# Load orders, a split weight load and a norm in parts, in a two-sequence encoder layer

## The chip, the cores and the metric

The kernel runs on 8 cores of one Trainium2 chip. Each core computes two of the 16 sequences by itself; the cores exchange nothing. The metric is the device time in microseconds of the slowest core. A core has five instruction queues that run independently and meet in semaphores: TensorE (PE, matmuls), VectorE (DVE), ScalarE (ACT), GpSimd (POOL) and SyncE (SP, which here only issues DMAs).

## The reference

For each sequence `x` (2048 tokens of 1024 numbers) and its 256 memory tokens `mem`:

```python
n1 = rmsnorm(h, g_mix)                       # h = x
q, k, v, u, gates = split(n1 @ w_in)         # 512, 128, 128, 512, 2048 wide
q, k = rope(rmsnorm(q)), rope(rmsnorm(k))    # 8 query heads, 2 key heads of 64
a = attention(q, k, v) @ w_attn_up           # over all 2048 tokens
p = (pool(u) @ pool_w * pool_scale) @ w_pool_up
h += (sigmoid(g_a) * a + sigmoid(g_p) * p) @ w_out
n2, mn = rmsnorm(h, g_cross), rmsnorm(mem, g_mem)
h += cross_attention(n2 @ w_xq, mn @ w_xkv) @ w_xo      # 4 heads of 256
n3 = rmsnorm(h, g_ffn)
h += relu(n3 @ w_ff1)**2 @ w_ff2             # 4096 wide
out = rmsnorm(h, g_final)
```

## The kernel before, in words

Activations lie transposed (channels on the 128 partitions, tokens along the free side). A sequence `s` is worked off in four blocks `tb` of 512 tokens (`block`, line 850). A block runs, in this order: eight gate pieces (`gates`, `sig`, `ups`, lines 856 to 891), the output projection, the cross-attention (the list `CROSS`, line 784), and the feed-forward layer in two halves `p_` (lines 1030 to 1061), each 128 matmuls with the first matrix (called F1 below) and 128 with the second (F2). Results are scaled by the final norm and written by `final` (line 1065) after the block's end, inside the next block's gates. In front of the second sequence's blocks stands `head(1)` (line 1099): 16 tiles `u_tile` of 8 matmuls each for the pooling branch, with the norm of the memory tokens (`mem_norm`, line 710: squares on ACT and POOL, sums on PE, then eight multiplications on DVE) ahead of tile 8, and then `mem_stage`, the memory's keys and values.

Beside this foreground runs a second stream of work, written as Python generators: the attention of the next block (`attn_gen`, line 631; 32 steps of 8 matmuls and 2 exponentials, and after each 8 steps a `finish`, line 679, which sums, inverts by Ln and Exp on ACT and multiplies on DVE), the next queries (`q_gen`), keys and values (`p1_kv`) and the first norm of the next sequence (`norm_gen`). What decides where a background step stands in the program is `pump` (line 252): the foreground pays one unit per 512-column matmul, and a generator is advanced once the units that it asked for with `yield` are paid. Work given to `later(units, fn)` is emitted the same way, in a list that is served from its front only. So all order is fixed when the program is built; on the chip each engine runs its own instructions in that order. What a generator has not done when a block needs it, `drain_bg` (line 234) emits in one go: the attention at line 898, between the third gate piece and the first `ups`.

Buffers that matter here: `h`, the residual rows of a block, loaded by `load_h` (line 841) after the last block's output has been written from it; `xs`, a half of 256 tokens of the next sequence, loaded by `load_half`, normalised into `n1`; `cs`, the rotary tables of 512 tokens, loaded by `next_rope`; `wbg`, 4096 columns that hold either the query weights (`P_Q`) or, in columns 0 to 2047, the key and value weights (`P_KV`). `wbg` is filled by DMAs of the POOL queue, which convert from float32; the weights of the foreground (four slots of `wbuf`) come by the SP queue, one load emitted at each `release`. PSUM has eight banks; the foreground of the feed-forward layer and of `head` rotates through three (`FEW`, line 324).

In the last feed-forward layer of the first sequence the background is `last_rows(0)` (line 1123) and then the attention of the second sequence's block 0, paced at 17 units a step (line 1149):

```python
for k in norm_gen(s + 1, (6, 7)):
    yield {"load": 40, "squares": 12}.get(k, 6)
mem_load(s + 1)
for c in p1_kv((3,), 12, gbank):
    yield c
load_bg(P_Q)
yield 40
for c in q_gen(0, 9, gbank, (RS,)):
    yield c
```

Of the kernel before, what the change touches and what calls it, by code (L numbers as in the profile page):

```python
# [142 lines left out]
P_KV, P_U, P_Q = 0, 1, 2  # L143
# [13 lines left out]
def plen(pid):  # L157
    return PLEN.get(pid, PW)


def build_core(n_seq=2):
# [4 lines left out]
    wst = nc.dram_tensor("wst", [NPIECE, 128, PW], F32, kind="ExternalInput").ap()  # L166
# [8 lines left out]
    S = Sched()  # L175
    st = ExitStack()
    with st:
        def sb(name, shape, dt):
            return st.enter_context(nc.sbuf_tensor(name, shape, dt))
# [33 lines left out]
        wbg = sb("wbg", [128, PW], BF16)  # L213
        ps = st.enter_context(nc.psum_tensor("ps", [128, 8, 512], F32))

        def PS(b):
            return ("ps", b)
# [23 lines left out]
        def later(units, fn):  # L241
            delayed.append([units, fn])
# [29 lines left out]
        def mm(out, lhsT, rhs, start, stop, reads, writes, units=1.0):  # L272
            pump(units)
            S.op("pe", lambda e: e.matmul(out, lhsT=lhsT, rhs=rhs, start=start, stop=stop), reads, writes)  # L274
# [5 lines left out]
        def act(out, in_, func, reads, writes, bias=None, scale=None, accum=None):  # L280
            kw = {}
            if bias is not None:
                kw["bias"] = bias
            if scale is not None:
                kw["scale"] = scale
            if accum is not None:
                kw["accum_out"] = accum
            S.op("act", lambda e: e.activation(out=out, in_=in_, func=func, **kw), reads, writes)  # L288
# [38 lines left out]
        def mbank():  # L327
            for _ in range(len(mset[0])):
                b = mset[0][nextrot("m", len(mset[0]))]
                if b not in S.live:  # L330
                    S.live.add(b)
                    return b
            raise AssertionError("no bank whose result has been read")
# [52 lines left out]
        def flat(keys):  # L386
            return [k for g in keys for k in g]

        def sq256(x, xk, split):
            act(SQb[:, 0:split, :], x[:, 0:split, :], AF.Square, flat(xk[0:split // 2]), [("SQb", 0)])  # L390
            tt("pool", SQb[:, split:8, :], x[:, split:8, :], x[:, split:8, :], ALU.mult, flat(xk[split // 2:4]), [("SQb", 1)])

        def stat256(bank, pr, split):
            for kc in range(8):
                mm(ps[:, bank, 0:256], ones_bf[:], SQb[:, kc, :], kc == 0, kc == 7,
                   [("SQb", 0 if kc < split else 1), "ones"], [PS(bank)], units=0.5)
            act(PR[:, pr, :], ps[:, bank, 0:256], AF.Ln, [PS(bank)], [("PR", pr)], bias=EPS, scale=1.0 / 1024.0)
            act(PR[:, pr, :], PR[:, pr, :], AF.Exp, [("PR", pr)], [("PR", pr)], scale=-0.5)

        def apply256(x, xk, gcol, pr, out_fn, n_dve=8):  # L400
            for kc in range(n_dve):
                o, ok = out_fn(kc)
                stt(o, x[:, kc, :], vec[:, gcol + kc:gcol + kc + 1], PR[:, pr, :], ALU.mult, ALU.mult,
                    xk[kc // 2] + [("PR", pr), "vec"], [ok])
            for kc in range(n_dve, 8):
                o, ok = out_fn(kc)
                act(x[:, kc, :], x[:, kc, :], AF.Copy, xk[kc // 2] + ["vec"], xk[kc // 2],
                    scale=vec[:, gcol + kc:gcol + kc + 1])
                tt("pool", o, x[:, kc, :], PR[:, pr, :], ALU.mult, xk[kc // 2] + [("PR", pr)], [ok])


        RS = dict(t=(Fb[:, 0, :], Fb[:, 1, :], Fb[:, 2, :]), tk=(("Fb", 0), ("Fb", 1), ("Fb", 2)),
                  sq=PT[:, 0, 0, :], sqk=("PT", 0), cs=cs[:], csk=["cs"], q="cs")
# [4 lines left out]
        def rope_mm(wcol, wkey, w, tb, b, R=RS):  # L418
            for kc in range(8):
                mm(ps[:, b, :], w[:, wcol + kc * 128: wcol + (kc + 1) * 128], n1[:, kc, tb * 512:tb * 512 + 512],  # L420
                   kc == 0, kc == 7, [wkey] + n1k(tb, kc), [PS(b)])
            act(R["sq"], ps[:, b, :], AF.Square, [PS(b)], [R["sqk"]])
            S.live.add(b)
# [14 lines left out]
        def load_rope(tb, R=RS):  # L438
            S.dma("sp", lambda e: e.dma_start(out=R["cs"], in_=rope_d[tb].rearrange("p (a t) -> p a t", t=512)),
                  R["q"], writes=R["csk"])  # L440
# [4 lines left out]
        def next_rope():  # L445

            if ropes["loaded"] + 1 < len(rope_seq):
                ropes["loaded"] += 1
                load_rope(rope_seq[ropes["loaded"]])
# [4 lines left out]

        def load_bg(pid):
            n = plen(pid)
            S.dma("pool", lambda e: e.dma_start(out=wbg[:, 0:n], in_=wst[pid][:, 0:n]), "wbg", writes=["wbg"])


        XSK = [[("xs", k)] for k in range(4)]  # L460
# [5 lines left out]
        XB1 = [(xs[:], XSK, "xs")]  # L466

        def load_half(s, i, bufs):
            x, xk, key = bufs[i % len(bufs)]
            S.dma("sp", lambda e: e.dma_start(out=x, in_=xH[s, i].rearrange("p (kc t) -> p kc t", t=256)),  # L470
                  key, writes=flat(xk))

        def n1_out(i):
            return lambda kc: (n1[:, kc, i * 256:(i + 1) * 256], ("n1", i, kc))

        def n1k(tb, kc):
            return [("n1", 2 * tb, kc), ("n1", 2 * tb + 1, kc)]

        def norm_gen(s, halves, ready=False):
            for n, i in enumerate(halves):  # L480
                if n or not ready:
                    load_half(s, i, XB1)
                    yield "load"
                sq256(xs[:], XSK, 4)
                yield "squares"
                stat256(mbank(), 0, 4)
                yield "sums"
                apply256(xs[:], XSK, C_GMIX, 0, n1_out(i))
                yield "rows"
# [104 lines left out]
        def p1_kv(tbs, c, bank):  # L594
            for tb in tbs:
                use_rope(tb)
                b = kv_mm(tb, bank)
                yield c
                kv_rest(tb, b, bank)
                next_rope()  # L600
                yield c
# [5 lines left out]
            copy(eng, utok[:, kt, :], ps[:, b, :], [PS(b)], [("ut", kt)])  # L607


        def q_gen(tb, c, bank, scratch):  # L610
            use_rope(tb)
            for ch in range(4):
                R = scratch[ch % len(scratch)]
                b = bank()
                rope_mm(ch * 1024, "wbg", wbg, tb, b, R)
                yield c
                rope_rest(b, bank(), C_GQ, C_GQS, qb[:, ch, :], ("q", ch), R)
                if ch == 3:
                    next_rope()
                yield c  # L620

        phase = [0]
# [80 lines left out]
        def mnk(kc):  # L703
            return ("U", 8 + kc // 2)

        def mem_load(s):
            S.dma("sp", lambda e: e.dma_start(out=xs[:], in_=memB[s].rearrange("p (kc t) -> p kc t", t=256)),
                  "xs", writes=flat(XSK))

        def mem_norm(part=None):  # L710
            if part in (None, 0):
                sq256(xs[:], XSK, 4)
            if part in (None, 1):
                stat256(mbank(), 0, 4)
            if part in (None, 2):
                apply256(xs[:], XSK, C_GMEM, 0, lambda kc: (mn[:, kc, :], mnk(kc)))
# [124 lines left out]
        def load_h(s, tb):  # L841
            src = xB[s, tb].rearrange("p (kc t) -> p kc t", t=512)
            for q in range(2):
                S.dma("sp", lambda e, q=q: e.dma_start(out=h[:, q * 4:q * 4 + 4, :], in_=src[:, q * 4:q * 4 + 4, :]),
                      ("hx", q), writes=[("h", k) for k in range(q * 4, q * 4 + 4)])
# [4 lines left out]
        def block(s, tb, A=None, C=None, c0=0):  # L850
# [40 lines left out]
                release()  # L891

            gates(0)
            later(0, lambda: load_h(s, tb))
            gates(1)
            gates(2)
            sig(0)
# [132 lines left out]
            for p_ in range(2):  # L1030
                for q4 in range(4):
                    w, wk = piece(P_F1 + p_ * 8 + q4)
                    for i4 in range(4):
                        i = q4 * 4 + i4
                        b = mbank()
# [12 lines left out]
                for q4 in range(4):  # L1048
                    w, wk = piece(P_F1 + p_ * 8 + 4 + q4)
                    for j2 in range(2):  # L1050
                        j = q4 * 2 + j2
                        b = mbank()
# [46 lines left out]
        def head(s):  # L1099
            w, wk = piece(P_U)  # L1100
            for kt in range(16):
                if kt == 8:
                    mem_norm()
                u_tile(kt, w, wk, mbank(), "act" if kt % 2 else "dve")
            release()
            mem_stage()
# [16 lines left out]
        def last_rows(s):  # L1123
            for k in norm_gen(s + 1, (6, 7)):
                yield {"load": 40, "squares": 12}.get(k, 6)
            mem_load(s + 1)
            for c in p1_kv((3,), 12, gbank):
                yield c
            load_bg(P_Q)
            yield 40  # L1130
            for c in q_gen(0, 9, gbank, (RS,)):
                yield c

        next_rope()
# [146 lines left out]
```

How the kernel before makes its waits and increments, by code:

```python
        def run(ename, eng):  # L96
            waited = {}
            for o in ops:
                if o["eng"] != ename:
                    continue
                for k, v in o["dma_waits"].items():
                    if waited.get(("d", k), 0) < v:
                        eng.wait_ge(dsems[k], v)
                        waited[("d", k)] = v
                for e2, d in o["eng_deps"].items():
                    mi = ops[d]["msidx"]
                    si, v = mi // CAP, mi % CAP + 1
                    if waited.get((e2, si), 0) < v:
                        eng.wait_ge(esems[e2][si], v)
                        waited[(e2, si)] = v
                ins = o["fn"](eng)
                if o["dma"] is not None:
                    ins.then_inc(dsems[o["dma"]], 16)
                elif o.get("ms"):
                    ins.then_inc(esems[ename][o["msidx"] // CAP], 1)
# [17 lines left out]
        @block.sync  # L133
        def _(eng):
            run("sp", eng)
            for k in self.dma_keys:
                eng.wait_ge(dsems[k], self.dma_total[k] * 16)
```

## Time and profile before

| | us |
|---|---|
| median of 3 runs (2413.45, 2421.51, 2775.96) | 2421.51 |
| profiled execution, own time | 2416.01 |
| its span (slowest core, first to last instruction) | 2414.5 |
| spans of the eight cores | 2397.5 to 2414.5 |
| PE busy in the span | 2243.8 (93%) |
| DVE, ACT, POOL busy | 1432.2, 1321.7, 606.8 |
| share of PE in the chain of work that ended last | 82% |

Times inside the trace are microseconds from the span's start. The first sequence's four blocks run from about 205 to 1297, `head(1)` from 1295 to 1362, the second sequence's blocks after it. A row of the timeline names start, duration, engine, source line, instruction, what it writes and reads, shape and how many instructions were merged; in brackets stands how long the engine was idle before it and what released it. A helper records most operations, so the source line is that of the helper (L274 is any matmul, L288 any activation, L291 any tensor-tensor operation), and the operands tell which stage a row belongs to: `n,wbuf` are projections of normalised rows, `U,wbuf` projections of `U` (F2 and others), `wbuf,n` the u tiles, `n,wbg` query or key projections, `qb,kT` and `PT,V` attention, `Fb,ones_bf` the sums of a `finish`, `SQb` and `n,ones_bf` the sums of squares of a norm.

### The profile page before, as it was taken

The numbers are of one execution on the slowest core, as the hardware profiler recorded it, in microseconds if no ns is written. First come the engines' busy times: TensorE is split into PE (matmuls) and PEld (weight loads), VectorE is DVE, ScalarE is ACT, GpSimd is POOL, SyncE is SP. The second block draws the span as 40 slices with busy tenths as digits, with TensorE's granted clock in tenths as the row PEclk, the third lists the DMA queues.
The fourth block names the chain that finished last, engine by engine and source line by source line (L and its number), as shares of the span: only waits on it lengthen the run. The fifth ranks groups of instructions, "written<-read, shape, count | busy, mean of one in ns | idle before, by whom it ended". The sixth has DMA issues, their size and how long they took to land.

```text
span 2414.5 us, 37129 instructions; the slowest of 8 cores (2397.5 to 2414.5 us)
## 1 busy us (share of the span) xinstructions
PE 2243.8 (93%) x11768; PEld 948.7 (39%) x11768; DVE 1432.2 (59%) x1944; ACT 1321.7 (55%) x1943; POOL 606.8 (25%) x478
## 2 busy tenths in 40 slices
PE   5888799989998999999998899999999999999997
PEld 2333333334333433344433344334433343334443
DVE  4844467656665668745467556675567656773513
ACT  4686365456554565565254656556565556555511
POOL 3303134131331224221331031322124131321131
PEclk9999899999999999999999999999999999999999
DMA  8677999762235533363534342334323342325342
GB/s 210 120 153 134 212 213 207 204 205 100 106 117 166 176 117 123 105 206 135 162 118 105 105 149 102 108 111 160 141 105 123 122 177 97 112 97 201 121 152 93
DMA packets 51165, 342.25 MB, mean 142 GB/s; under 512 B 5920, under 2 KB 6048, under 8 KB 17568
## 3 DMA queue, kind: packets, MB, share of 16 engines
q1 hardware_dynamic: 44064, 295.23, 35.1%
q0 software_dynamic: 6912, 44.65, 12.3%
q8 instruction: 101, 1.65, 0.3%
q14 instruction: 88, 0.72, 0.1%
HBM read 338.36 MB, written 46.14 MB: 159 GB/s over the span
## 4 chain that ended last, share of the span: by engine, by line
PE 82%; DVE 5%; DMA 5%; ACT 4%; issue 4%; POOL 1%; DVEq 0%; ACTq 0%; POOLq 0%; SPq 0%
PE ps L274 81%; DMA wbuf<-wst 2%; ACT Fm L288 2%; DMA wsc<-wbuf 1%; ACT PT L288 1%; DVE xst L956 1%; ACT Fb L288 1%; DVE h L291 1%; DMA wbuf<-wsc 1%; DVE Fb L291 1%; DMA wbg<-wst 0%; PE ps L278 0%; DVE n L294 0%; DVE Fm L291 0%; DVE PN L298 0%
## 5 line engine op out<-in xcount | busy, mean ns | idle before, releaser
L274 PE MATMUL ps<-n,wbuf 128*128 128x512 bf16 x3616 | 839.6, 381 | 45.0 <-ACT Fm L288 15.2
L274 PE MATMUL ps<-U,wbuf 128*128 128x512 bf16 (+1 forms) x3456 | 780.2, 376 | 3.5 <-DMA wbuf<-wst 2.5
L288 ACT ACTIVATE PT<-ps 128x1024 bf16<-128x1024 f32 (+1 forms) x536 | 509.4, 1000 | 260.4 <-PE ps L274 229.1
L291 DVE TENSOR_TENSOR Fb<-Fb,PT 128x1024 f32<-128x1024 f32 x427 | 579.3, 1357 | 65.2 <-ACT PT L288 32.3
L274 PEld LDWEIGHTS ps<-n,wbuf 128*128 128x128 bf16 x3616 | 341.2, 98 | 495.9 <-issue 120.4
L274 PEld LDWEIGHTS ps<-U,wbuf 128*128 128x128 bf16 x3456 | 327.2, 98 | 425.3 <-issue 70.0
L291 POOL TENSOR_TENSOR U<-Fm 128x512 bf16<-128x512 f32 x192 | 241.0, 1255 | 767.1 <-DVE Fm L291 345.1
L298 DVE TENSOR_SCALAR Fm<-ps 128x512 f32<-128x512 f32 x128 | 88.4, 691 | 199.1 <-PE ps L274 199.1
L291 DVE TENSOR_TENSOR Fm<-ps,Fm 128x512 f32<-128x512 f32 x128 | 85.6, 688 | 137.6 <-PE ps L274 93.1
L291 POOL TENSOR_TENSOR h<-h,Fm 128x512 f32<-128x512 f32 x64 | 117.9, 1842 | 190.4 <-DVE Fm L291 190.4
L291 POOL TENSOR_TENSOR U<-h 128x512 bf16<-128x512 f32 x64 | 76.1, 1190 | 352.7 <-PE ps L274 269.0
L274 PE MATMUL ps<-qb,kT 64*128 64x512 bf16 x1024 | 158.1, 381 | 7.0 <-ACT PT L288 5.4
L274 PE MATMUL ps<-PT,V 128*64 128x512 bf16 x1024 | 160.2, 393 | 3.4 <-DVE oT L291 3.4
L288 ACT ACTIVATE U<-Fm 128x512 bf16<-128x512 f32 x128 | 80.6, 630 | 150.7 <-DVE Fm L298 150.3
L291 DVE TENSOR_TENSOR Fm<-ps,rst 128x512 f32<-128x512 f32 x128 | 88.3, 690 | 115.2 <-PE ps L274 114.9
L288 ACT ACTIVATE Fm<-Fm 128x1024 f32<-128x1024 f32 (+1 forms) x136 | 139.8, 1030 | 9.5
L291 DVE TENSOR_TENSOR h<-ps,h 128x512 f32<-128x512 f32 x128 | 86.4, 688 | 78.1 <-PE ps L274 77.9
L288 ACT ACTIVATE Fm<-ps,nbg 128x512 f32<-128x512 f32 x128 | 87.4, 684 | 75.8 <-PE ps L274 71.9
L288 ACT ACTIVATE Fm<-ps 128x512 f32<-128x512 f32 x136 | 81.0, 596 | 56.8 <-PE ps L274 56.8
L302 ACT ACTIVATE U<-ps 128x512 bf16<-128x512 f32 (+1 forms) x128 | 80.0, 648 | 52.4 <-PE ps L274 38.9
L291 POOL TENSOR_TENSOR n<-h 128x512 bf16<-128x512 f32 x32 | 51.8, 1620 | 220.6 <-DVE h L291 207.1
L288 ACT ACTIVATE n<-h,vec_sb 128x512 bf16<-128x512 f32 x64 | 46.2, 721 | 99.2 <-DVE h L291 99.2
(129 smaller groups left out, 1768.4 us busy)
## 6 DMA issues: line engine op xcount, KB each, us to landing
wbuf<-wsc SPq DMA_DIRECT2D x154, 1024.0 KB, 4.9
wbuf<-wsc SPq DMA_DIRECT2D x56, 768.0 KB, 5.2
wbuf<-wst POOLq DMA_DIRECT2D x33, 1024.0 KB, 14.4
wsc<-wbuf SPq DMA_DIRECT2D x22, 1024.0 KB, 15.1
h<-xB SPq DMA_DIRECT2D x16, 1024.0 KB, 7.9
outB<-h SPq DMA_DIRECT2D x16, 1024.0 KB, 4.5
xs<-xH SPq DMA_DIRECT2D x10, 1024.0 KB, 8.9
cs<-rope SPq DMA_DIRECT2D x13, 512.0 KB, 4.5
```

Source lines behind the costliest of these rows:

```text
L274: S.op("pe", lambda e: e.matmul(out, lhsT=lhsT, rhs=rhs, start=start, stop=stop), reads, writes)
L288: S.op("act", lambda e: e.activation(out=out, in_=in_, func=func, **kw), reads, writes)
L291: S.op(eng, lambda e: e.tensor_tensor(out=out, in0=in0, in1=in1, op=op), reads, writes)
L298: S.op("dve", lambda e: e.tensor_scalar(out=out, in0=in0, scalar1=s1, scalar2=None, op0=op0), reads, writes)
L302: S.op("act", lambda e: e.activation(out=out, in_=in_, func=AF.Copy), reads, writes)
L956: S.op("dve", lambda e: e.tensor_reduce(out=xst[:, z, t0:t1], in_=ps[:, b, :].rearrange("p (a n) -> p a n", a=2), op=ALU.max, axis=mybir.A ...
```

## The change

- `load_h` is put off to 40 units after the first gate piece (before: 0 units).
- In `norm_gen` the load of every half but the first of a call is put off by 14 units; the 40 units up to its squares still count from the old place.
- In `q_gen` the next rotary table's load is put off by 10 units.
- The dependence key of `wbg` is split in two, `wbg` for columns 0 to 2047 and `wbg2` for the rest. In `last_rows` the query weights come in two loads: the upper half before the keys and values of the last 512 tokens, the lower half after them; 16 units instead of 40 follow, and the chunks are computed in the order 2, 3, 0, 1.
- In `head` the memory norm's squares, sums and multiplications stand ahead of u tiles 7, 9 and 11 (before: all ahead of tile 8).

```diff
--- before.py
+++ after.py
@@ -454,7 +454,14 @@
 
         def load_bg(pid):
             n = plen(pid)
-            S.dma("pool", lambda e: e.dma_start(out=wbg[:, 0:n], in_=wst[pid][:, 0:n]), "wbg", writes=["wbg"])
+            S.dma("pool", lambda e: e.dma_start(out=wbg[:, 0:n], in_=wst[pid][:, 0:n]), "wbg",
+                  writes=["wbg"] if n <= 2048 else ["wbg", "wbg2"])
+
+        def load_q(half):
+
+            c = half * 2048
+            S.dma("pool", lambda e: e.dma_start(out=wbg[:, c:c + 2048], in_=wst[P_Q][:, c:c + 2048]), ("wbq", half),
+                  writes=[("wbg", "wbg2")[half]])
 
 
         XSK = [[("xs", k)] for k in range(4)]
@@ -478,7 +485,10 @@
 
         def norm_gen(s, halves, ready=False):
             for n, i in enumerate(halves):
-                if n or not ready:
+                if n:
+                    later(14, lambda i=i: load_half(s, i, XB1))
+                    yield "load"
+                elif not ready:
                     load_half(s, i, XB1)
                     yield "load"
                 sq256(xs[:], XSK, 4)
@@ -607,16 +617,16 @@
             copy(eng, utok[:, kt, :], ps[:, b, :], [PS(b)], [("ut", kt)])
 
 
-        def q_gen(tb, c, bank, scratch):
+        def q_gen(tb, c, bank, scratch, chunks=range(4)):
             use_rope(tb)
-            for ch in range(4):
+            for n, ch in enumerate(chunks):
                 R = scratch[ch % len(scratch)]
                 b = bank()
-                rope_mm(ch * 1024, "wbg", wbg, tb, b, R)
+                rope_mm(ch * 1024, ("wbg", "wbg2")[ch // 2], wbg, tb, b, R)
                 yield c
                 rope_rest(b, bank(), C_GQ, C_GQS, qb[:, ch, :], ("q", ch), R)
-                if ch == 3:
-                    next_rope()
+                if n == 3:
+                    later(10, next_rope)
                 yield c
 
         phase = [0]
@@ -891,7 +901,7 @@
                 release()
 
             gates(0)
-            later(0, lambda: load_h(s, tb))
+            later(40, lambda: load_h(s, tb))
             gates(1)
             gates(2)
             sig(0)
@@ -1099,8 +1109,8 @@
         def head(s):
             w, wk = piece(P_U)
             for kt in range(16):
-                if kt == 8:
-                    mem_norm()
+                if kt in (7, 9, 11):
+                    mem_norm(kt // 2 - 3)
                 u_tile(kt, w, wk, mbank(), "act" if kt % 2 else "dve")
             release()
             mem_stage()
@@ -1124,11 +1134,12 @@
             for k in norm_gen(s + 1, (6, 7)):
                 yield {"load": 40, "squares": 12}.get(k, 6)
             mem_load(s + 1)
+            load_q(1)
             for c in p1_kv((3,), 12, gbank):
                 yield c
-            load_bg(P_Q)
-            yield 40
-            for c in q_gen(0, 9, gbank, (RS,)):
+            load_q(0)
+            yield 16
+            for c in q_gen(0, 9, gbank, (RS,), (2, 3, 0, 1)):
                 yield c
 
         next_rope()
```

## Rows read from the trace of the kernel before

**Rows 1.** Waits of PE in the whole span: total us, times, longest.

```profile
PE ps L274 <- DMA wbg<-wst: 7.5, 2, 4.3
PE ps L274 <- DVE utok L304: 7.3, 4, 4.4
...
PE ps L274 <- DMA wbuf<-wsc: 5.0, 1, 5.0
```

**Rows 2.** The same of core 0, the fastest, from 1285 to 1350.

```profile
PE ps L274 <- DVE utok L304: 5.1, 2, 4.4
```

**Rows 3.** Timeline of PE, last feed-forward layer of the first sequence.

```profile
1177.20 5.56 PE L274 MATMUL ps<-U,wbuf 128*128 128x512 bf16 x25
1187.10 3.15 PE L274 MATMUL ps<-n,wbg 128*128 128x512 bf16 x7 [4.35 <-DMA wbg<-wst]
```

**Rows 4.** Timeline of POOL around the load of the query weights.

```profile
1164.29 1.06 POOL L291 TENSOR_TENSOR U<-Fm 128x512 bf16<-128x512 f32 x1 [2.88 <-ACT Fm L288]
...
1175.56 0.59 POOL L457 DMA_DIRECT2D wbg<-wst  x1
```

**Rows 5.** Loads of `wbg`: the half-sized one at 793.57, and all four.

```profile
wbg<-wst POOLq DMA_DIRECT2D x1, 512.0 KB, 8.2
...
DMA to landing us min/median/max: 8.2/10.9/15.6
```

**Rows 6.** Busy time by engine, then granted clock (0.57), in stretches behind three stops.

```profile
1187.00:1193.00 6.00, 5.90 (x16) 2.15 (x17) 0.00 (x0) 0.60 (x1) 0.00 (x0) 0.57 0.03 12
...
1302.00:1309.00 7.00, 6.55 (x18) 2.40 (x19) 1.66 (x4) 1.82 (x3) 0.00 (x0) 0.56 0.09 19
...
1391.00:1397.00 6.00, 5.78 (x15) 2.06 (x16) 0.77 (x2) 1.46 (x3) 0.00 (x0) 0.50 0.00 0
```

**Rows 7.** Timeline of all engines, start of `head(1)`.

```profile
1296.15 2.72 DVE L291 TENSOR_TENSOR h<-h,Fm 128x512 f32<-128x512 f32 x1
...
1296.47 0.41 PE L274 MATMUL ps<-Fb,ones_bf 128*64 128x512 bf16 x2
...
1300.90 0.69 DVE L291 TENSOR_TENSOR oT<-ps,Fb 128x512 bf16<-128x512 f32 x1 [2.03 <-ACT Fb L288]
1301.51 0.68 DVE L304 CAST utok<-ps 128x512 bf16<-128x512 f32 x1
...
1302.44 3.57 PE L274 MATMUL ps<-n,ones_bf 128*128 128x512 bf16 x8 [4.38 <-DVE utok L304]
...
1323.98 1.03 PE L274 MATMUL ps<-SQb,ones_bf 128*128 128x256 bf16 x8 [1.78 <-ACT SQb L288]
...
1326.11 4.03 DVE L294 SCALAR_TENSOR_TENSOR U<-xs,vec_sb,PR 128x256 bf16<-128x256 f32 x8 [3.57 <-ACT PR L288]
...
1333.35 3.61 PE L274 MATMUL ps<-wbuf,n 128*128 128x512 bf16 x16 [0.76 <-DVE utok L304]
```

**Rows 8.** Timeline of PE, the attention's end in the second sequence's first block.

```profile
1378.93 2.55 PE L274 MATMUL ps<-n,wbuf 128*128 128x512 bf16 x11
1381.41 0.60 PE L274 MATMUL ps<-qb,kT 64*128 64x512 bf16 x4
...
1391.22 0.64 PE L274 MATMUL ps<-Fb,ones_bf 128*64 128x512 bf16 x2 [2.43 <-DVE Fb L291]
...
1396.46 0.63 PE L274 MATMUL ps<-oT,wbuf 128*128 128x512 bf16 x1
```

**Rows 9.** Timelines of SP, ACT, POOL: second half of a pair, block 1.

```profile
525.74 0.33 SPq L470 DMA_DIRECT2D xs<-xH  x1
526.22 14.89 SPq L363 DMA_DIRECT2D wbuf<-wsc  x4
...
532.21 1.06 ACT L288 ACTIVATE SQb<-xs 128x1024 bf16<-128x1024 f32 x1 [0.69 <-DMA xs<-xH]
...
534.40 1.89 POOL L291 TENSOR_TENSOR SQb<-xs 128x1024 bf16<-128x1024 f32 x1
```

**Rows 10.** Timeline of SP, start of block 1.

```profile
480.16 6.11 SPq L844 DMA_DIRECT2D h<-xB  x2
```

## The prediction, made before the changed kernel was run

> **What bounds the kernel.** PE is busy for 93% of the span and makes up 82% of the chain that ended last, so time is to be had only where PE stops. I read the waits of PE first, for the size of the stops, and then the timelines around each place that the diff touches. Three things are to be seen. PE waits for weights that come by SP once in the whole run, for 5.0 us [rows 1], so a blocked SP queue costs little now. The long stops that the change can reach lie in one stretch, where the second sequence's work is squeezed in beside the first's: 4.35 us for the query weights [rows 3], 4.38 us at the start of `head(1)` [rows 7], and the end of the attention in the next block [rows 8]. Core 0, the fastest, has the same 4.4 us stop [rows 2], so these are made by the program's order, and what they give comes off the slowest core too. And behind each of the three the granted clock is 0.50 to 0.57 for some 6 or 7 us, with PE busy [rows 6]: near the lower of the two levels (1.2 instead of 2.4 GHz). Such a stop costs about 3 us more than its own length.
>
> **The change, part by part.** A unit is one 512-column matmul, 5.56 / 25 = 0.22 us [rows 3].
>
> *Query weights.* Before, one load is issued at 1175.6 [rows 4], and PE, there at 1187.10 - 4.35 = 1182.75, stops [rows 3]. Behind it, six microseconds at 0.57 lose 6 x 0.43 = 2.6 us [rows 6]. Now the background is 40 - 16 = 24 units earlier, 5.3 us, so PE asks for chunk 2 at 1177.5. Its half needs no buffer that is still in use; its issue stands in POOL's queue at the latest behind the multiplication that ends at 1165.4 [rows 4]. No load of the upper half is in the trace; the nearest is the 512 KB load of the same tile, 8.2 us, and the longest of the four took 15.6 [rows 5]. So it lands between 1173.6 and 1181.0. The lower half waits for the same readers as the whole did and goes at 1175.6: between 1183.8 and 1191.2. Chunk 0 is asked for four waits of 9 units and 18 matmuls after chunk 2: 54 x 0.22 = 11.9 us, at 1189.4. With the median of 10.9 us both are there, by 1.2 and 2.9 us; the half-size row is nearer still. I take the whole stop: 4.35 + 2.6 = **6.9 us**, down to 0.8 if the first is 3.5 us late and the clock falls again. POOL issues one more DMA, 0.6 us, at a place where it idles (2.88 us ahead of its row).
>
> *The background is 24 units earlier.* The query chunks and the whole attention behind them shift, at 17 units a step. Two stops hang on where that attention stands.
>
> First, `head`. There the second `finish` falls six matmuls into tile 0 (1296.47). DVE then waits 2.03 us for its Ln and Exp, tile 0's copy stands behind it in DVE's queue, `finish` has taken one of the three banks, and so the final norm's sums need tile 0's bank: 4.38 us [rows 7]. The slow clock adds 7 x 0.44 = 3.1 us [rows 6]. 24 units earlier the `finish` falls 18 matmuls ahead of the end of F2; the sums then take a bank that F2 has left, and DVE's wait stands behind tiles with 16 matmuls each. What is late next is the last residual row: its addition took 2.72 us and a square follows, about 1.5 us past the moment when PE wants the sums. So 7.5 - 1.5 = **6 us**; bounds 7.5, and nothing if the stop only moves.
>
> Second, the attention's end. Eleven matmuls before the third gate piece ends, the last paced step ran; two steps with scores, one without and `finish` were left for `drain_bg`. From there, 1381.4, to the last `oT` matmul of `ups(0)`, 1396.46, it takes 15.1 us [rows 8]. Now the due times are 18 units and 1 unit ahead of the piece's end, so both full steps (8 matmuls each, 1.2 us by the row of four) are emitted inside the gates, where PE has other work between them. What stays: the last four `PT,V` matmuls (0.6), the 2.43 us that `finish` waits for DVE's sums, and the 5.2 us from there to 1396.46, less half of it if the clock is full: 5.6 us. 15.1 - 2.4 - 5.6 = 7.1; if the 2.4 us stop still takes the clock down, 2.6 less, so 4.5 to 7.1. I take **6 us**.
>
> *Memory norm in parts.* ACT's squares stood just ahead of the sums: 1.78 us of PE. Behind them DVE stood still for 3.57 us, waiting for `PR`, and its 4.03 us of multiplications made a tile wait 0.76 us [rows 7]. With two tiles between squares and sums and two more ahead of the multiplications, the first two waits go. The 4.03 us stay on DVE and now meet the attention's sums ahead of tile 11; the next copy is late by about that much, which three banks cover to within a few tenths. 1.78 + 0.76 - 0.5 = **2 us**, bounds 0 and 2.5. The memory tokens are ready four tiles ahead of `mem_stage`.
>
> *Second halves put off by 14 units.* SP does not follow PE's position; a later emission changes only what stands ahead in its queue. In block 1 a weight piece waits behind `xs` (525.74, then 526.22). `ups` of that stretch pays 17 units before the release and the load would come at 26, so the two swap; block 2 is alike. `xs` landed 6.4 us after issue, ACT took it up at once, POOL at 534.40, 2.2 us later [rows 9]; POOL is the later one, so a delay up to 2.2 us is covered. I take 0. The squares still count from the old place, so nothing makes room for a longer delay. The Trainium skill's "DMA: Bandwidth & Descriptors", in "Issuing engines are not separate DMA queues", says that all DMAs run on the same 16 engines and interleave; by that, a megabyte put ahead of `xs` costs it up to its own share, an estimate of 2.4 us a time at the page's 436 GB/s, and the sum would be 0.4 us smaller (twice 2.4 - 2.2). Of the other two pairs one has three attention steps of 15.3 units up to its squares, and the other, beside F1, is like block 1: 0.
>
> *`load_h` at 40 units, rotary table at 10.* `load_h` leaves the list behind `final(7)`, 17 units after the first gate piece; 40 units is the fourth matmul of `ups(0)`, ahead of its release and of `xs`. No SP instruction is emitted between, so SP's order is the same (outputs, `h`, `xs`, weights, as at 480.16 [rows 10]) and so are its waits: 0. The 5.0 us stop [rows 1] behind that row stays. The table's load likewise passes no release within its 10 units: 0.
>
> Sum: 6.9 + 6 + 6 + 2 = 21 us. Against the profiled execution's own 2416.0 (span 2414.5 and 1.5 around it) that is 2395. That execution lies 5.5 us below the median and between the two lowest runs, whose mean is 2417.5; I give 2396 for the median after.
>
> **Rivals.** (1) *The stops only move.* An attention that is shifted meets other tiles; a `finish` may stop PE elsewhere for the same 7.5 us, and the drain keeps its length through added ACT work in the gates. Then 6.9 + 2 = 9 remains: 2407. For it: the first stop is a coincidence of two streams. Against it: the PE timeline shows none at the other `finish` places of the feed-forward layers.
>
> (2) *A half is late.* At 15.6 us [rows 5] chunk 2 waits 3.5 us and the clock falls: 21 - 6.1 = 15, 2401. DVE normalises the last half with eight multiplications like those of 4.03 us [rows 7] just when POOL issues. "SBUF — State Buffer", under "SBUF: two separate sides", of the Trainium skill warns that DVE operations in a two-port mode keep GpSimd from writing its descriptors, which would hold this load back. The half-size load of 8.2 us was issued without such work beside it, so the trace does not settle it.
>
> (3) *Nothing is left of it*: what PE gains it waits for at the next DMA, 2416. Against it: one 5.0 us wait for SP's weights in the run [rows 1].
>
> (4) *Slower: each `finish` of the shifted attention stops PE.* Price 7.5 each, as at 1302.44 [rows 6, 7]. Three fall at new places (F1, F2, the last u tile): 22.5, less the 7.5 that exist now, the 6.9 and the 2: +6, 2422. It decides from two and a half stops on; `finish` needs a bank and DVE's wait in each of them, but only where copies of 8-matmul tiles stand behind it did it stop PE.
>
> **Chances and numbers.** Forecast 0.6, rivals (1) 0.2, (2) 0.1, (3) 0.05, (4) 0.05. Range: below, all bounds at their best, 6.9 + 7.5 + 7.1 + 2.5 = 24 from the lowest run of 2413.5: 2389, 2388 with a little for another lowest run; above, rival (1) with a median that lies 5.5 over the profile: 2413. A change of under 2% (48 us), about what a measurement of this kernel can tell from none, is near certain, since all stops that the change touches make 24: within 2% 0.97, faster 0.01, slower 0.02.
>
> **What would show it.** No PE wait for `wbg` near 1180; no stop over 2 us between 1290 and 1330; squares of the memory norm over a microsecond ahead of their sums; from the end of the third gate piece to the last `oT` matmul of `ups(0)` under 8 us in the second sequence's first block; SP's order at each block's start unchanged, the 5.0 us wait still there; `xs` behind a weight piece near 526 with PE's wait for `SQb` unchanged. Wrong would be a new PE stop over 4 us with a `finish` next to it, or a first chunk that waits.

## The result, and the profile after

The predicted time was 2396 us, in a range of 2388 to 2413. The changed kernel's four runs gave 2391.62, 2393.97, 2548.66 and 2744.21 us, with a median of 2471.31; the four of the kernel before on the same chip gave 2413.45 to 2775.96, with a median of 2513.81. In two runs of each kernel the cores of one die had a lower granted clock than the others, and the ratios given here leave such runs out. The ratio is 0.990 (95% interval 0.986 to 0.994). In a longer series (experiment 9) the changed kernel had a median of 2392.13 against 2410.84 us, and the ratio is 0.9925 (0.9911 to 0.9938): **about 18 us faster**, between 15 and 21, and so within 2%. The median of the four runs lies far outside the range; the runs of 2391.62 and 2393.97 and the median of the longer series lie inside it, 2 to 4 us under the forecast.

The profiled execution took 2393.97 us, 22.0 less than the one before. The page's head, then four of PE's waits on the slowest core (total us, times, longest):

```profile
span 2392.4 us, 36912 instructions; the slowest of 8 cores (2370.9 to 2392.4 us)
...
PE 2224.8 (93%) x11543; PEld 948.6 (40%) x11768; DVE 1433.5 (60%) x1944; ACT 1321.5 (55%) x1943; POOL 611.1 (26%) x479
```

```profile
PE ps L274 <- DMA wbuf<-wsc: 7.3, 2, 4.2
...
PE ps L274 <- DMA wbg<-wst: 4.0, 1, 4.0
...
PE ps L274 <- DVE utok L304: 1.0, 2, 0.7
...
PE ps L274 <- DVE Fb L291: 2.1, 3, 1.4
```

Against [rows 1], the 4.4 us stop for `utok` is gone, and of the two waits for `wbg` one is left, at the start of the run. The SP weights are still waited for: the two waits are at the fifth gate piece of block 2 and of the second sequence's last block.

**Query weights.** POOL's loads of the two halves, how long each took to land, and PE when it asks for chunks 2, 3 and 0 (the rows of eight `n,wbg` matmuls):

```profile
1157.75 1.06 POOL L291 TENSOR_TENSOR U<-Fm 128x512 bf16<-128x512 f32 x1 [2.88 <-ACT Fm L288]
1158.75 0.59 POOL L463 DMA_DIRECT2D wbg<-wst  x1
...
1169.03 0.59 POOL L463 DMA_DIRECT2D wbg<-wst  x1
```

```profile
wbg<-wst POOLq DMA_DIRECT2D x1, 512.0 KB, 6.0
wbg<-wst POOLq DMA_DIRECT2D x1, 512.0 KB, 7.9
```

```profile
1170.87 1.89 PE L274 MATMUL ps<-n,wbg 128*128 128x512 bf16 x8
...
1176.70 1.89 PE L274 MATMUL ps<-n,wbg 128*128 128x512 bf16 x8
...
1182.53 1.89 PE L274 MATMUL ps<-n,wbg 128*128 128x512 bf16 x8
```

Chunk 2 is asked for 12.1 us after its half was issued, chunk 0 13.5 us after its own; they land in 6.0 and 7.9. No row carries a wait, and eight matmuls take 1.89 us where the seven of [rows 3] took 3.15.

**Start of `head(1)`.** Granted clock of the stretch (the number before the last two), then PE at the final norm's sums and at the memory norm's sums, DVE at the `finish` that falls near by, and the memory norm on ACT and DVE:

```profile
1286.00:1293.00 7.00, 6.34 (x32) 2.35 (x31) 4.77 (x5) 4.17 (x6) 1.38 (x1) 1.00 0.80 150
```

```profile
1286.52 1.67 PE L274 MATMUL ps<-n,ones_bf 128*128 128x512 bf16 x6
1288.81 0.38 PE L274 MATMUL ps<-n,ones_bf 128*128 128x512 bf16 x1 [0.61 <-ACT n L288]
...
1307.43 1.04 PE L274 MATMUL ps<-SQb,ones_bf 128*128 128x256 bf16 x8
```

```profile
1280.64 0.69 DVE L291 TENSOR_TENSOR oT<-ps,Fb 128x512 bf16<-128x512 f32 x1 [2.07 <-ACT Fb L288]
...
1285.22 2.72 DVE L291 TENSOR_TENSOR h<-h,Fm 128x512 f32<-128x512 f32 x1
...
1303.11 1.05 ACT L288 ACTIVATE SQb<-xs 128x1024 bf16<-128x1024 f32 x1
...
1313.83 4.02 DVE L294 SCALAR_TENSOR_TENSOR U<-xs,vec_sb,PR 128x256 bf16<-128x256 f32 x8
```

DVE still stands still for 2.07 us in that `finish`, but 6 us ahead of the sums, behind a tile of F2. What is late next is the last residual row, 0.61 us. The memory norm's squares end 3.3 us ahead of their sums, and DVE's multiplications find `PR` ready. Of the three stops in [rows 7], 4.38, 1.78 and 0.76 us, none is left; the longest of the stretch is the 0.61.

**The attention's end.** PE from the end of the third gate piece to the last `oT` matmul of `ups(0)`, and the clock behind the stop:

```profile
1361.60 0.39 PE L274 MATMUL ps<-n,wbuf 128*128 128x512 bf16 x1
1362.27 0.41 PE L274 MATMUL ps<-PT,V 128*64 128x512 bf16 x2 [0.29 <-ACT PT L288]
1363.19 0.41 PE L274 MATMUL ps<-PT,V 128*64 128x512 bf16 x2 [0.51 <-ACT PT L288]
1365.00 0.64 PE L274 MATMUL ps<-Fb,ones_bf 128*64 128x512 bf16 x2 [1.41 <-DVE Fb L291]
...
1369.25 0.38 PE L274 MATMUL ps<-oT,wbuf 128*128 128x512 bf16 x1
```

```profile
1365.00:1369.00 4.00, 3.66 (x11) 1.46 (x13) 0.69 (x1) 1.95 (x3) 0.00 (x0) 0.60 0.00 0
```

1369.25 - 1361.99 = 7.3 us, where [rows 8] took 15.1. A stop of 1.41 us for DVE's sums is left, and behind it the clock is still at 0.60.

**The segments.** One slowest core says little of 20 us when equal cores differ by 20. So I take, on all eight cores, the starts of four rows that each of these kernels has: the issue of the third output (early in the first sequence's last block), the first `u` tile of `head(1)`, the `h` load of the second sequence's first block, and the rotary load after it. Mean us between them:

| profiled run | output to first tile | `head(1)` | to rotary load | sum |
|---|---|---|---|---|
| before | 262.0 | 68.1 | 56.4 | 386.5 |
| after | 257.8 | 59.3 | 48.8 | 365.9 |
| after, old start of queries | 255.2 | 64.6 | 55.7 | 375.5 |
| before, shift alone | 264.0 | 61.0 | 48.1 | 373.1 |
| before, norm in parts alone | 261.4 | 64.8 | 55.7 | 381.9 |
| before, load orders alone | 261.6 | 68.0 | 56.3 | 385.9 |
| after, `finish` on tile 0 | 256.5 | 67.7 | 48.4 | 372.6 |
| after, short steps at the end | 258.1 | 60.5 | 43.5 | 362.2 |

The change takes 20.6 us out of these three; the changed kernel profiled again (experiment 9) has a sum of 365.5. Differences in the text are of unrounded means. Kernels that are alike in the first segment (before, norm in parts) differ there by 0.6 us. The stretches before and behind them differ by up to 4 us from run to run of kernels that are alike there, and no part of the change is read from that.

### The profile page after: what moved, and what is told of

It reads as the page before. It is cut to its first block, busy times and chain, and to the rows that moved or that the text cites. A ratio compares the mean times of both kernels' runs of the same rounds, so it can differ in the third digit from the quotient of the medians.

```text
span 2392.4 us, 36912 instructions; the slowest of 8 cores (2370.9 to 2392.4 us)
## 1 busy us (share of the span) xinstructions
PE 2224.8 (93%) x11543; PEld 948.6 (40%) x11768; DVE 1433.5 (60%) x1944; ACT 1321.5 (55%) x1943; POOL 611.1 (26%) x479
## 3 DMA queue, kind: packets, MB, share of 16 engines
q0 software_dynamic: 7056, 44.65, 12.2%
## 4 chain that ended last, share of the span: by engine, by line
PE 82%; DVE 5%; DMA 4%; issue 4%; ACT 4%; POOL 1%; DVEq 0%; ACTq 0%; SPq 0%; POOLq 0%
PE ps L274 81%; ACT Fm L288 1%; DMA wbuf<-wst 1%; DMA wsc<-wbuf 1%; DMA wbuf<-wsc 1%; ACT PT L288 1%; DVE n L294 1%; DVE h L291 1%; ACT Fb L288 1%; DVE xst L966 1%; DVE Fb L291 0%; DMA wbg<-wst 0%; PE ps L278 0%; DMA xs<-xH 0%; DVE h L294 0%
## 5 line engine op out<-in xcount | busy, mean ns | idle before, releaser
L274 PE MATMUL ps<-n,wbuf 128*128 128x512 bf16 x3510 | 830.0, 382 | 50.7 <-DMA wbuf<-wst 12.8
L288 ACT ACTIVATE n<-h 128x512 bf16<-128x512 f32 x32 | 20.2, 631 | 143.7 <-DVE h L291 143.7
## 6 DMA issues: line engine op xcount, KB each, us to landing
wsc<-wbuf SPq DMA_DIRECT2D x22, 1024.0 KB, 13.5
```

## The experiments

**1. Everything but the shift.** The query chunks start where they did; the halves and the norm's parts stay.

```diff
-            yield 16
+            yield 40
```

> The changed kernel with 40 units again behind the second half's load, so that the queries and the attention stand where they stood before; the halves, the norm's parts and the load orders stay. My theory (the shift of 24 units gives 12 of the 21 us): about 12 us slower than the changed kernel, 9 us faster than before; no PE wait for wbg, but the 4.4 us wait for a u tile's copy at the start of head(1) is back, and from the third gate piece's end to the last oT matmul in the second sequence's first block it takes about 15 us again. Rival (the split load alone gives it all): as fast as the changed kernel, neither stop back.

Measured: 2402.9 against 2410.63 us, ratio 0.9967 (0.9948 to 0.9986), 8 us faster. The stop at the head is back on its slowest core:

```profile
1288.88 3.49 PE L274 MATMUL ps<-n,ones_bf 128*128 128x512 bf16 x8 [4.38 <-DVE utok L304]
```

```profile
1367.84 0.61 PE L274 MATMUL ps<-qb,kT 64*128 64x512 bf16 x2 [2.84 <-ACT PT L288]
...
1373.30 0.64 PE L274 MATMUL ps<-Fb,ones_bf 128*64 128x512 bf16 x2 [1.97 <-DVE Fb L291]
...
1378.15 0.38 PE L274 MATMUL ps<-oT,wbuf 128*128 128x512 bf16 x1
```

So is the drained attention. Near 1180 PE waits for no `wbg` load on any core. The first segment, 262.0 to 255.2, is the query weights by themselves: 6.8 us.

**2. The shift alone.** The whole load of the kernel before, the background 12 units earlier at each of the two halves' loads.

```diff
-                yield {"load": 40, "squares": 12}.get(k, 6)
+                yield {"load": 28, "squares": 12}.get(k, 6)
```

> The kernel before, with the two 40-unit pauses behind the loads of halves 6 and 7 cut to 28, so that everything in the background behind them, the single load of the query weights too, comes 24 units earlier. My theory: both attention stops go (6 + 6 us), the 4.35 us wait for the query weights stays: about 12 us faster than before, unless the squares of half 7, now 12 units after their load, wait for it (up to 3 us back). Rival (the shift as such is worth nothing, the stops only move): within 2 us of before, with a new PE stop of over 4 us next to a finish.

Measured: 2398.69, ratio 0.9956 (0.9939 to 0.9974), about 11 us less. The two stops of the attention go as in the changed kernel (61.0 and 48.1 in the table), and the memory norm's stays; the query weights are waited for longer, 4.1 to 7.1 us on the eight cores. On the slowest:

```profile
1176.41 3.57 PE L274 MATMUL ps<-n,wbg 128*128 128x512 bf16 x8 [7.08 <-DMA wbg<-wst]
...
1296.82 0.38 PE L274 MATMUL ps<-n,ones_bf 128*128 128x512 bf16 x1 [0.61 <-ACT n L288]
...
1314.19 0.82 PE L274 MATMUL ps<-SQb,ones_bf 128*128 128x256 bf16 x6 [1.78 <-ACT SQb L288]
```

So the shift and the halves are separate gains, and the first needs the second to be kept whole.

**3. The norm's parts alone.**

```diff
-                if kt == 8:
-                    mem_norm()
+                if kt in (7, 9, 11):
+                    mem_norm(kt // 2 - 3)
```

> The kernel before with the memory norm's squares, sums and multiplications ahead of u tiles 7, 9 and 11, nothing else. My theory: 2 us faster (between 0 and 2.5), the 1.78 us wait for SQb in head(1) gone, the 4.4 us wait for the tile's copy still there. Rival (the norm's parts make the stop at the start of head go, by taking POOL's squares away from it): 7 to 9 us faster.

Measured: 2407.4, ratio 0.9994 (0.997 to 1.0017): in the whole time it can't be told from nothing. In the segments it gives 3.3 and 0.7 us. PE at the sums, on the slowest core, shows the stop of 4.38 and none at the memory norm:

```profile
1290.19 3.57 PE L274 MATMUL ps<-n,ones_bf 128*128 128x512 bf16 x8 [4.38 <-DVE utok L304]
...
1311.01 0.60 PE L274 MATMUL ps<-SQb,ones_bf 128*128 128x256 bf16 x4
```

**4. The three later loads alone** (second halves, rotary table, `h`).

```diff
-                if n or not ready:
+                if n:
+                    later(14, lambda i=i: load_half(s, i, XB1))
+                    yield "load"
+                elif not ready:
...
-                    next_rope()
+                    later(10, next_rope)
...
-            later(0, lambda: load_h(s, tb))
+            later(40, lambda: load_h(s, tb))
```

> The kernel before with the three put-off loads alone (residual rows at 40 units, second halves at 14, rotary tables at 10). My theory: 0 us (within 1 us); SP's order differs only in the second halves, which stand behind one weight piece more; PE's waits for SQb near 520 and 536 as before, or up to 0.5 us longer. Rival (the orders free the SP queue and earlier weights are worth time): 3 us or more faster, and the wait of PE for the weights of the fifth gate piece in block 1 (2.5 to 5 us by core) gone.

Measured: 2413.94, ratio 1.0009 (0.9989 to 1.003), and 0.6 us in the segments: nothing. The only change in SP's order is that `xs` stands behind a second weight piece. The expectation of at most 0.5 us more for `SQb` near 536 was missed all the same: in block 1 six of the eight cores wait 0.4 to 1.4 us longer, 0.7 us in the mean of all eight, which the whole time doesn't show.

**5. The stop brought back.** The attention's first eight steps and the last eight keep 17 units; eight steps at 19.8 and eight at 14.2 move the second `finish` back onto tile 0, with the end where it was.

```diff
-attn_gen(17.0)
+attn_gen([17.0, 19.8, 14.2, 17.0])
```

> The changed kernel with the second sequence's first attention paced 17, 19.8, 14.2, 17 units a step in its four groups of eight: its second finish falls on u tile 0 again (24 units later than in the changed kernel), and the third group catches up, so that the attention's end stays where the change put it. My theory (a finish on tile 0 makes the stop at the start of head): the 4.4 us wait for a u tile's copy is back, with the slow clock behind it, 5 to 7.5 us slower than the changed kernel; the end in the next block as in the changed kernel. Rival (the stop went with the memory norm's move or the earlier squares, not with the finish): no such wait, same time as the changed kernel.

Measured: 2404.25 against 2414.0, ratio 0.9957 (0.9943 to 0.9971), where the changed kernel has 0.9925 on another chip: the ratios differ by 0.0032, or 8 us. `head(1)` goes from 59.3 to 67.7, the end stays (48.4), and 1.3 us leave the first segment, where eight steps now come later: 6.7 us in the three. DVE's and PE's rows are those of [rows 7] again:

```profile
1285.46 0.41 PE L274 MATMUL ps<-Fb,ones_bf 128*64 128x512 bf16 x2
...
1290.54 0.69 DVE L291 TENSOR_TENSOR oT<-ps,Fb 128x512 bf16<-128x512 f32 x1 [2.03 <-ACT Fb L288]
...
1292.08 3.47 PE L274 MATMUL ps<-n,ones_bf 128*128 128x512 bf16 x8 [4.38 <-DVE utok L304]
```

This is the plainest of the runs: nothing was changed but where one `finish` and the steps on either side of it stand, and the 4.38 us came back to the hundredth, with a cost of 7 to 8.

**6. Short steps at the end.** The last eight steps at 13.4 units, so that the attention ends inside the third gate piece.

```diff
-attn_gen(17.0)
+attn_gen([17.0, 17.0, 17.0, 13.4])
```

> The changed kernel with the last group of eight steps of that attention paced at 13.4 units instead of 17 (31 units earlier), so that its last step and its finish come before the third gate piece ends and drain_bg finds nothing. My theory (what is left of the drain, 0.29 + 0.51 + 1.41 us of waits and matmuls at half clock, is the drain's own price): 3 to 4 us faster than the changed kernel. Rival (the steps crowd ACT in the gates and the time comes back there): within 1 us of it, with longer waits for Fm in the gates.

Measured: 2397.21 against 2414.0, ratio 0.9934 (0.9913 to 0.9956), in the whole time no different from the changed kernel: the 3 to 4 us that were expected can't be seen there. In the segments 5.2 us come out of the last and 1.2 go into `head(1)`; 3.7 are left in the three. PE shows that nothing drains and the clock holds (1.00):

```profile
1363.59 0.41 PE L274 MATMUL ps<-Fb,ones_bf 128*64 128x512 bf16 x2
1363.93 0.39 PE L274 MATMUL ps<-n,wbuf 128*128 128x512 bf16 x1
...
1366.53 0.38 PE L274 MATMUL ps<-oT,wbuf 128*128 128x512 bf16 x1
```

```profile
1362.00:1367.00 5.00, 4.95 (x24) 2.11 (x24) 0.69 (x1) 3.43 (x5) 0.00 (x0) 1.00 0.00 0
```

**7. The fifth gate piece first.** The wait of 5.0 us for SP's weights [rows 1] is PE at the fifth gate piece of block 1, behind `h` and `xs`. Here these two are emitted a release later.

```diff
-            later(40, lambda: load_h(s, tb))
+            later(46, lambda: load_h(s, tb))
...
-                load_half(s + 1, halves[0], XB1)
+                later(6, lambda: load_half(s + 1, halves[0], XB1))
```

> The changed kernel with the residual rows at 46 units instead of 40 and the first half of a pair put off by 6 units, so that in SP's queue the weights of the fifth gate piece stand ahead of the 3 MB of h and xs at a block's start. My theory (at 40 units the put-off changes no order; the wait for that piece is a place in the queue): the PE wait for the fifth gate piece in blocks 1 and 2 of the first sequence (0 to 3.7 us by core, 5.0 in the slowest core of the kernel before) goes, with about 2 us of slow clock behind it, 3 to 6 us faster than the changed kernel. Rival (the chip's memory sets that time, whatever the order): the wait stays or moves to the sixth piece, within 1 us.

Measured: 2397.98, ratio 0.9923 (0.99 to 0.9946): the same as the changed kernel, not 3 to 6 us faster. In block 1 the wait for the fifth piece's weights is gone on all eight cores (0.5 us for DVE is left), but on four of them PE waits 1.1 to 2.6 us for the sixth. In the second sequence's last block all eight wait 1.1 to 3.8 us for the sixth piece, where before the change they waited 1.7 to 4.8 for the fifth: the stop moved by one piece.

**8. The last two together**, with the edits of 6 and 7.

> The changed kernel with both: the last group paced at 13.4 units and the fifth gate piece ahead of h and xs. My theory: the two add, 6 to 10 us faster than the changed kernel. Rival: no faster than the better of the two.

Measured: 2389.71, ratio 0.9898 (0.9881 to 0.9915). That is 0.0027 or 6 to 7 us under the changed kernel's 0.9925, but the intervals overlap, and so do those of 7 and 8: that the two add isn't shown by this run.

**9. The changed kernel again, 8 again, and both loads behind two more pieces.** The third has the short steps of 6, `h` at 78 units, and the first half of `xs` emitted at the fourth step of the next queries.

```diff
-            later(40, lambda: load_h(s, tb))
+            later(78, lambda: load_h(s, tb))
...
-            if halves:
-                load_half(s + 1, halves[0], XB1)
-            for c in q_gen(tb + 1, 10, mbank, (RS,) if halves else (RS, RX)):
+            for n, c in enumerate(q_gen(tb + 1, 10, mbank, (RS,) if halves else (RS, RX))):
+                if halves and n == 3:
+                    load_half(s + 1, halves[0], XB1)
```

> The changed kernel itself, beside the kernel before on one chip, for a narrower ratio. My theory (four stops gone, 20.6 us by the segments of the first trace, all else equal): ratio 0.9915, within 0.989 to 0.9935. Rival (the first comparison's 1.0% was partly luck, or partly the load orders): 0.995 or nearer to 1.

> The changed kernel with the last group of attention steps paced at 13.4 units and the fifth gate piece ahead of h and xs, once more, now beside the changed kernel on one chip. My theory: 6 to 8 us faster than the changed kernel (4 from the pace, 3 from the order). Rival: no difference outside the interval.

> As e8_both, but with h at 78 units and the first half of a pair loaded in the middle of the next queries, so that the fifth to seventh gate pieces each go as soon as their slot is free, one or two megabytes of h or xs between them. My theory (the wait that is left in blocks 1 and 2 of e7 and e8, 1 to 2.6 us, is the sixth piece's behind h and xs): that wait goes, 2 to 4 us faster than e8_both, unless xs now lands after its squares are due. Rival (the memory's rate sets it): as e8_both.

Measured against 2410.84: 2392.13, ratio 0.9925 (0.9911 to 0.9938); 2387.17, 0.9908 (0.9893 to 0.9923); 2382.84, **0.9891 (0.9876 to 0.9906)**. The first confirms the ratio that was expected. The second is 5 us under the changed kernel where 6 to 8 were expected, with intervals that overlap. The last beats both kernels: about 26 us under the kernel before by its ratio, 9 under the changed one, with intervals that don't meet. SP's order in block 1, and the first wait of PE there that is left:

```profile
487.06 7.45 SPq L363 DMA_DIRECT2D wbuf<-wsc  x2
494.66 0.33 SPq L477 DMA_DIRECT2D xs<-xH  x1
496.13 0.32 SPq L363 DMA_DIRECT2D wbuf<-wsc  x1
496.55 1.11 SPq L854 DMA_DIRECT2D h<-xB  x2
```

```profile
496.56 0.81 PE L274 MATMUL ps<-n,wbuf 128*128 128x512 bf16 x3 [0.51 <-DVE Fb L294]
```

At the fifth piece 0.5 us are left on all eight cores, and the sixth isn't waited for; the waits in block 2 and in the second sequence's last block are gone too. From the first output to the second, block 1's stretch, the mean is 270.9 us, against 273.9 in the changed kernel that was measured beside it. It has a cost: on seven cores PE waits 1.4 to 2.6 us for the squares of the second half in block 1 or 2, in the changed kernel on two or three. `h` and `xs` were moved together, so neither move is shown by itself.

## Why the prediction was right and where it was wrong

**The step that failed is the last of the sum**: "That execution lies 5.5 us below the median and between the two lowest runs, whose mean is 2417.5; I give 2396 for the median after." It carries the difference of two profiled executions over to a median of few runs, as if every run were like the profiled one; what a long run does to a median was put at nothing, without a reason. One of the three runs shown stood at 2775.96, 354 us over the median; with two runs over 2500 among four, the median after is the mean of 2393.97 and 2548.66, 75 us over the forecast. It isn't the change that did it: the kernel before had two of four as well, and with its fourth run its median went from the 2421.51 that the forecast starts from to 2513.81, 92 us up. The range of 2388 to 2413 took in every bound of the kernel's own costs and none for this; how many such runs fall among four is luck. What the change does to the work was forecast: 21 us, against 20.6 in the segments, 22.0 between the profiled executions and about 18 in the longer series. By its terms:

| term | predicted us | measured us | from |
|---|---|---|---|
| query weights | 6.9 | 6.8 | experiment 1, first segment |
| head's stop, by the shift | 6 | 5.2 (7.1 without the parts) | 1 to after; before to 2 |
| attention's end | 6 | 4.4 | 1 to after: 7.0 less 2.5 |
| memory norm in parts | 2 | 4.0 | experiment 3: 3.3 + 0.7 |
| later loads | 0 | 0 (-0.2 to -0.7 in block 1) | experiment 4; the two traces of after |

*Query weights: right.* The issue came behind the very multiplication that the sum named, 12.1 us ahead of the first request (1177.5 - 1165.4 had been forecast), and the halves landed in less than the bound of 8.2. The clock's share is in the 6.8: the stops of 3.5 to 4.9 us alone would not make it.

*Rival (2), a half late, did not come.* DVE's eight multiplications ran over the issue of the first half at 1158.75, as this row shows, and it landed in 6.0 us, less than the other:

```profile
1155.85 4.03 DVE L294 SCALAR_TENSOR_TENSOR n<-xs,vec_sb,PR 128x256 bf16<-128x256 f32 x8
```

The Trainium skill's warning in "SBUF — State Buffer", "SBUF: two separate sides", is of DVE operations in a two-port mode; these multiplications did not hold the load back here, and no run tests others.

*Head's stop: right, with its mechanism.* The forecast named the `finish` that DVE waits in, the copy behind it and the bank; experiment 5 shows that chain by itself. What was named as late next, the last residual row, is there with 0.61 us instead of 1.5. That the shift gives 7.1 us without the norm's parts and 5.2 beside them is in part a double count: with the shift alone (2) the tile's wait of 0.76 us is down to 0.29 as well.

*Attention's end: the mechanism right, the size 1.6 us too large.* From gate piece to last `oT` it took 7.3 us instead of 15.1, 7.8 less, where the sum's upper bound was 7.1. But that is not all gain: the first segment grew by 2.5 us between experiment 1 and the changed kernel, as it would if steps that no longer drain at the end run ahead of tile 0 (experiment 5, which puts eight of them off again, gives 1.3 of it back). I had costed their matmuls at the end only. What stayed is the stop that the sum kept, 1.4 instead of 2.4 us, with the clock behind it at 0.60; experiment 6 shows what it was worth in the segments, 5.2 - 1.2 = 4.0 us.

*Memory norm: undersized by half.* The two waits of 1.78 and 0.76 us went, and the 0.5 that I charged for a late copy did not come: 2.5 us. Of the other 1.5, at the attention's end experiment 3 shows 1.97 instead of 2.43 us for DVE's sums, which accounts for 0.5. Another 0.4 lie behind the other stop of `head(1)`: from the final norm's sums to the next attention step it takes 6.7 us there instead of 7.1 in the mean of the cores, but 5.7 to 7.3 from core to core, so it may be chance. The rest stays open.

*Later loads: right, almost.* `load_h` at 40 units left SP's order as it was, and the wait at the fifth gate piece is there still: 0.5 to 3.9 us on the eight cores of the changed kernel, 2.6 to 5.0 before. Experiment 9, with `h` at 78 units and `xs` later too, has it gone. The swap of `xs` and a weight piece did cost something. In the changed kernel's block 1, on SP, ACT and PE:

```profile
514.03 7.47 SPq L363 DMA_DIRECT2D wbuf<-wsc  x2
521.86 0.33 SPq L477 DMA_DIRECT2D xs<-xH  x1
```

```profile
531.47 1.06 ACT L288 ACTIVATE SQb<-xs 128x1024 bf16<-128x1024 f32 x1 [3.83 <-DMA xs<-xH]
```

```profile
532.67 0.60 PE L274 MATMUL ps<-SQb,ones_bf 128*128 128x256 bf16 x4 [1.43 <-ACT SQb L288]
533.68 0.60 PE L274 MATMUL ps<-SQb,ones_bf 128*128 128x256 bf16 x4 [0.41 <-POOL SQb L291]
```

ACT takes `xs` up 9.6 us after its issue, 3.1 later than the 6.5 of [rows 9], and PE waits 1.84 us, where the eight cores before show 0.88 or 0.89. That is two cores of eight in this run and five in the longer series; the others still show 0.88 to 0.89. The mean loss is (2 x 0.96) / 8 = 0.2 us in the one, 0.4 in the other and 0.7 in experiment 4. The Trainium skill's rule that all DMAs share the same 16 engines ("DMA: Bandwidth & Descriptors", "Issuing engines are not separate DMA queues") had made it an estimate of 2.4 us of delay and 0.2 of loss a time; the measured 3.1 is over that, and over the 2.2 that I took as covered. It was too small to count.

*A reading that was wrong: SP's weights.* "PE waits for weights that come by SP once in the whole run" [rows 1] follows the names in the list of waits, and a wait goes under the releaser that came last by the profile. On the same core of the kernel before two more stand under DVE and ACT:

```profile
777.82 1.44 PE L274 MATMUL ps<-n,wbuf 128*128 128x512 bf16 x3 [4.44 <-DVE Fm L291]
...
2207.51 3.61 PE L274 MATMUL ps<-n,wbuf 128*128 128x512 bf16 x16 [2.78 <-ACT Fm L288]
```

Both are the fifth gate piece, of block 2 and of the second sequence's last block. The first one's load was issued at 764.41 and took 13.2 us to land, at 777.6; the second one's at 2197.91 and 9.4 us, at 2207.3. PE goes on 0.2 us after each, and on core 2 it goes on before that DVE row ends. So it was 12.2 us of waits instead of 5.0, and a blocked SP queue did cost something: this is what experiments 7 to 9 work on. The sum of the forecast doesn't rest on it, since the change left SP's order at these places as it was.

*The other rivals.* (1) fell: no core shows a PE wait over a microsecond from 1200 to 1340, where each had two before, and the drain went from 15.1 to 7.3. Its way of going is real all the same, as experiment 7 shows for another wait, which moved from the fifth piece to the sixth. (3) fell, since about 18 us are left of 21. (4) fell: the `finish` at 1280.64 has DVE waiting 2.07 us and PE not at all; 16-matmul tiles cover it.

## What to carry to other kernels

A paced background stream has places where its short tail (a sum, an inverse, a copy) falls onto foreground tiles too short to cover it; moving the stream by a fixed number of units adds no work, and is worth checking against each such place before any operation is made faster. Price a PE stop with the slow clock behind it, and count the work that leaves one stretch in the stretch that it goes to. When a load is put off so that another goes first, look at SP's order in the trace: `h` at 40 units changed nothing, at 46 with `xs` put off by 6 the wait moved by a piece, and at 78 with `xs` later still it was gone. And hold a wait against the landing of the load that stands there before believing the name beside it.

## What the runs showed of the hardware

A short stop costs clock as well: gaps of 0.29, 0.51 and 1.41 us within 3 us, with two pairs of matmuls between them, left the granted clock at 0.60 for the next four, as the stops of 2.4 to 4.4 us did in [rows 6]. A gap of 0.61 us at the head (1288.81) left it at 1.00, and so did the stop of 1.78 us in [rows 7] (1.00 from 1323 to 1327).

The addition of a residual row (`h` plus `Fm`, both in SBUF) took DVE 0.69 us in 63 of its 64 rows on the slowest core and 2.72 in the one that has a GpSimd multiplication beside it: here it starts at 1285.22, and GpSimd's is this row, which ends at 1287.38:

```profile
1285.47 1.91 POOL L291 TENSOR_TENSOR SQb<-xs 128x1024 bf16<-128x1024 f32 x1
```

That DVE waits there agrees with what "SBUF — State Buffer" of the Trainium skill, under "SBUF: two separate sides", says of the port pair that the two engines share: the one that starts first holds it for its whole instruction, and the other is blocked. The trace shows it as 0.69 plus about 2.0, with DVE's row ending 0.56 us after GpSimd's. Two things don't fit: DVE's row starts 0.25 us before GpSimd's and is still the one that waits, as far as these starts can be trusted, and the eight multiplications at 1155.85 took 4.03 us with a GpSimd addition beside them (1157.75), where those of the memory norm, without one, took 4.02. It is the residual row's addition that was late next at the head, and it has the same 2.72 us in [rows 7].
